# A state-space and attention layer: angle tables counted in turns, scores and softmax placed ahead of the state groups

**Profile.** How to read it: one execution, slowest core, us unless ns; L and a number is a source line. 1 busy time by engine, 2 the same in 40 slices (tenths; PEclk the granted TensorE clock), 3 DMA queues, 4 the chain that set the end, 5 groups by cost and what they waited for, 6 DMA issues and landing times.

```text
span 269.8 us, 8452 instructions; the slowest of 8 cores (262.9 to 269.8 us)
## 1 busy us (share of the span) xinstructions
PE 207.5 (77%) x3360; PEld 183.1 (68%) x3360; DVE 151.3 (56%) x330; ACT 95.0 (35%) x186; POOL 85.9 (32%) x98
## 2 busy tenths in 40 slices
PE   5668999977494969783976648757878686699992
PEld 5668999977294958683766648657666564587870
DVE  0598879899789868999912002043433343245442
ACT  1791950009667243227040500014522232133331
POOL 1182577999999782643400000000000000000000
PEclk9789999997689599999599795979989998978888
DMA  5999977679902999545999999999999999500001
GB/s 137 298 314 316 336 253 172 282 110 284 361 10 61 303 304 323 163 142 126 276 315 354 321 349 338 326 298 312 332 323 323 342 336 301 199 6 2 4 2 39
DMA packets 19495, 63.35 MB, mean 235 GB/s; under 512 B 2304, under 2 KB 3456, under 8 KB 19200
## 3 DMA queue, kind: packets, MB, share of 16 engines
q1 hardware_dynamic: 18880, 62.02, 73.0%
q10 hardware_dynamic: 576, 0.79, 1.1%
HBM read 61.59 MB, written 1.21 MB: 233 GB/s over the span
## 4 chain that ended last, share of the span: by engine, by line
PE 36%; DVE 31%; issue 16%; ACT 9%; DMA 3%; SPq 2%; DVEq 1%; ACTq 0%
PE ps L1058 17%; PE ps L1266 7%; PE ps L1068 7%; DMA wur<-w_u 3%; DVE scan L842 2%; DVE wul L684 2%; PE ps L1201 2%; PE ps L1106 1%; DVE w_im L694 1%; ACT red L560 1%; DVE u_s L768 1%; DVE tmpn L675 1%; DVE sm L694 1%; DVE scan L835 1%; DVE mod L830 1%
## 5 line engine op out<-in xcount | busy, mean ns | idle before, releaser
L1058 PEld LDWEIGHTS ps<-z,raw 128*64 128x64 f32 x1408 | 52.2, 150 | 24.2 <-issue 24.1
L1058 PE MATMUL ps<-z,raw 128*64 128x66 f32 x1408 | 52.5, 236 | 12.7 <-issue 12.4
L654 ACT ACTIVATE cv<-ut,cols 128x64 f32<-128x64 f32 x44 | 17.0, 433 | 39.3 <-DVE ut L953 39.3
L1266 PE MATMUL ps<-raw,act 128*64 128x512 f32 x88 | 25.6, 640 | 2.1 <-issue 1.3
L996 PE MATMUL ps<-x,wuh 128*128 128x264 f32 (+1 forms) x128 | 21.3, 310 | 6.4 <-DVE x L681 3.7
L962 DVE SCALAR_TENSOR_TENSOR cv<-ut,cols,cv 128x64 f32<-128x64 f32 x88 | 21.2, 282 | 6.6 <-ACT cv L654 5.6
L953 DVE TENSOR_TENSOR ut<-ps,nv 128x132 f32<-128x132 f32 x22 | 6.5, 295 | 32.1 <-PE ps L1058 31.9
L996 PEld LDWEIGHTS ps<-x,wuh 128*128 128x128 f32 x128 | 18.9, 210 | 7.1 <-issue 7.1
L1058 PE MATMUL ps<-xw,raw 128*64 128x66 f32 x576 | 23.1, 242 | 0.6 <-issue 0.6
L1058 PEld LDWEIGHTS ps<-xw,raw 128*64 128x64 f32 x576 | 21.1, 155 | 3.1 <-issue 2.9
L1120 PE MATMUL ps<-vh,x 128*128 128x256 f32 x80 | 16.5, 302 | 0.0
(11 more groups left out here) (221 smaller groups left out, 387.8 us busy)
## 6 DMA issues: line engine op xcount, KB each, us to landing
raw<-w_stream SPq DMA_DIRECT2D x100, 512.0 KB, 11.5
xraw<-x_seq SPq DMA_DIRECT2D x8, 265.0 KB, 8.2
wur<-w_u SPq DMA_DIRECT2D x8, 256.0 KB, 8.5
kr<-w_kv SPq DMA_DIRECT2D x1, 1024.0 KB, 14.8
vr<-w_kv SPq DMA_DIRECT2D x1, 1024.0 KB, 17.3
u_turn<-u_s SPq DMA_DIRECT2D x1, 928.0 KB, 7.3
uc<-u_turn SPq DMA_DIRECT2D x8, 116.0 KB, 5.2
bt<-scan_bt SPq DMA_DIRECT2D x1, 512.0 KB, 5.3
```

The source lines that it names most:

```text
L654: act.activation(cv[f % 2][:, part], ut[f % 2][:, part, 0:OWN], ACT.Identity, bias=cols[:, C_CB + t:C_CB + t + 1], scale=cols[:, C_CW + t: ...
L1058: ins = pe.matmul(out[part], w_[:, k, part], x[:, k, :], start=k == 0, stop=k == KD - 1)
L1266: ins = pe.matmul(ps[PARTS[half], DOWN_BANK, :], hidden[:, k, :], w_[:, half * D // 2:(half + 1) * D // 2], start=False, stop=k == KF - 1, ...
```

**Starting point.**

- time, three runs: 270.02 us median (269.14 to 271.31)
- the profiled execution: 271.31 us, span 269.8 us on its slowest core
- spans of the eight cores: 262.9 to 269.8 us
- busy: PE, DVE, ACT, POOL: 207.5, 151.3, 95.0, 85.9 us
- mean granted TensorE clock, that core: 0.884 of full speed
- moved by DMA: 63.35 MB, mean 235 GB/s

**Reference program.**

```python
q, k, v, u, gates = split(xn @ w_in)
q, k = rmsnorm per head (4 heads of 64)
z = q.k / 8; log_keep = where(mask, log_sigmoid(-z), 0)      # strictly causal
attn = exp(z + reverse cumulative sum of log_keep) @ v
abar = exp(lam * step); x_t = abar * x_(t-1) + bbar @ u_t    # complex, 32 groups x 64 states
y = Re(C x) + d * u
g = gelu(y); ssm = g * sigmoid(g @ w_glu + b_glu)
h = h + (sigmoid(gate_a) * (attn @ w_attn) + sigmoid(gate_s) * (ssm @ w_ssm)) @ w_o
up = causal depthwise conv of width 3 over rmsnorm(h) @ w_up
h = h + (silu(gate_f) * val_f) @ w_down
```

**Change tried.** The angle tables are kept as a number of turns. ScalarE forms index times rate with 16 `Copy` activations for each table (`turns`), VectorE takes the nearest whole number away in two operations (`less_whole`) where it had six, and the factor of two pi goes into the scale of `Sin`. The table of the window angles comes first now. Each wide table operation of VectorE works on 928 or 1056 elements a row, as before. The clearing of `u_m` goes from GpSimd to VectorE.

The norms of q and k come earlier on all engines, v's tiles turned around them. TensorE then does all scores before the first `window_inputs`, and softmax and attention run between the state groups, where they stood behind them. Gate units are spread over the waits, none is left behind the output of the states, and slots of the stream are opened in three steps (2, 3 and 8 units).

```diff
-OPENED = {34: 10, 46: 3}
+AT_SCORES, AT_VALUES, AT_STATES = 34, 36, 42
+OPENED = {AT_SCORES: 2, AT_VALUES: 3, AT_STATES: 8}
...
-                if i == min(OPENED):
+                if i == AT_SCORES:
+
+                    sp.wait_ge(z_ps, 1)
+                if i == AT_VALUES:
+
+                    sp.wait_ge(av_ps, 1)
+                if i == AT_STATES:
                     sp.wait_ge(st_read, KS)
                     sp.wait_ge(bu_ps, KS)
-                    sp.wait_ge(z_ps, 1)
-                if i == max(OPENED):
-
-                    sp.wait_ge(av_ps, 1)
...
                 input_map(r)
             pool.wait_ge(v_ps, KT)
...
+            def turns(i):
+
+                rate, ang, first, count = ((S_THT, sinw, K_NI, W), (S_PHT, w_im, K_CI, NC))[i]
+                act.wait_ge(tab_rate, i + 1)
+                for n in range(PAIRS):
+                    ins = act.activation(ang[:, n, :], const[:, first:first + count], ACT.Copy,
+                                         scale=s(rate)[:, n:n + 1])
+                ins.then_inc(tab_turns, 1)
+
             def table(i):
-                ang, co = ((w_im, w_re), (sinw, cosw))[i]
+                ang, co = ((sinw, cosw), (w_im, w_re))[i]
                 act.wait_ge(tab_ang, i + 1)
                 link(act.activation(co[:], ang[:], ACT.Abs))
-                act.activation(co[:], co[:], ACT.Sin, scale=-1.0, bias=halfpi[:])
-                act.activation(ang[:], ang[:], ACT.Sin).then_inc(tab_sin, 1)
+                act.activation(co[:], co[:], ACT.Sin, scale=-TURN_BELOW, bias=halfpi[:])
+                act.activation(ang[:], ang[:], ACT.Sin, scale=-TURN_BELOW).then_inc(tab_sin, 1)
             def win_out(n):
...
+
+                act.wait_ge(v_ps, min(i // 2 * 2 + 2, KT))
+                act.activation(v[:, i, :], ps[:, 4 + i // 2, (i % 2) * SBW:(i % 2 + 1) * SBW], ACT.Copy,
+                               scale=rv[:, 2 * i:2 * i + 1]).then_inc(v_set, 1)
+
+            def rate(r_, mean):
+
+                link(act.activation(r_, mean, ACT.Ln))
+                act.activation(r_, r_, ACT.Exp, scale=-0.5).then_inc(kr_a, 1)
+
+
+            win_out(0)
+            table(1)
+            act.wait_ge(kss_v, 1)
+            rate(sq[0][:], acc[:])
+            rate(sq[1][:], nv[:])
+            act.wait_ge(q_set, 1)
+            act.activation(qs[:, 0], qT[:].rearrange("p t q -> p (t q)"), ACT.Square).then_inc(qsq_set, 1)
+            act.wait_ge(rv_set, 1)
+            for i in range(3):
+                v_out(i)
+            act.wait_ge(kss_v, 2)
+            rate(qs[:, 0], qs[:, 1])
+            win_out(1)
+            v_out(3)
...
-
-            for t in range(2):
-                act.wait_ge(k_set, t + 1)
-                act.activation(sq[t][:], kT[:, t, :], ACT.Square).then_inc(ksq_set, 1)
-            act.wait_ge(rv_set, 1)
-
-            def v_out(i):
-
-                act.wait_ge(v_ps, min(i // 2 * 2 + 2, KT))
-                act.activation(v[:, i, :], ps[:, 4 + i // 2, (i % 2) * SBW:(i % 2 + 1) * SBW], ACT.Copy,
-                               scale=rv[:, 2 * i:2 * i + 1]).then_inc(v_set, 1)
-
-            def rate(r_, mean):
-
-                link(act.activation(r_, mean, ACT.Ln))
-                act.activation(r_, r_, ACT.Exp, scale=-0.5).then_inc(kr_a, 1)
-
-
-            v_out(0)
-            win_out(0)
-            act.wait_ge(kss_v, 1)
-            rate(sq[0][:], acc[:])
-            rate(sq[1][:], nv[:])
-            table(1)
-            v_out(1)
-            v_out(2)
-            act.wait_ge(q_set, 1)
-            act.activation(qs[:, 0], qT[:].rearrange("p t q -> p (t q)"), ACT.Square).then_inc(qsq_set, 1)
-            win_out(1)
-            v_out(3)
             v_out(4)
             act.wait_ge(um_zero, 1)
...
-            rate(qs[:, 0], qs[:, 1])
-            for n in range(2, 2 * KS):
-                win_out(n)
...
-                    gates_out(0)
-            gates_out(1)
-
-
             act.wait_ge(z_ps, 1)
             zs = ps[:, 0:KT, 0:HW]
             link(act.activation(aw[:], zs, ACT.Abs))
             link(act.activation(aw[:], aw[:], ACT.Exp, scale=-1.0))
+            win_out(2)
             act.activation(aw[:], aw[:], ACT.Ln, bias=1.0).then_inc(z_ln, 1)
-            gates_out(2)
+            win_out(3)
+            gates_out(0)
+            gates_out(1)
             act.wait_ge(suf_ps, 1)
             act.activation(aw[:], zs, ACT.Exp).then_inc(prob_set, 1)
+            win_out(4)
             act.wait_ge(av_ps, 1)
             for h in range(2):
                 part = slice(DH * h, DH * h + DH)
                 ins = act.activation(att[part], ps[part, AV_BANK, 0:HW]
                                      .rearrange("p (t two q) -> p two t q", two=2, q=W)[:, h], ACT.Copy)
             ins.then_inc(at_set, 1)
+            for n in range(5, 2 * KS):
+                win_out(n)
+            gates_out(2)
+            gates_out(3)
             act.wait_ge(y_sum, 1)
             act.activation(yg[:], yg[:], ACT.Gelu_apprx_tanh).then_inc(yg_set, 1)
...
+                    dve.tensor_scalar(s(S_THT), s(S_TH), 1.0 / TWO_PI, None, ALU.mult).then_inc(tab_rate, 1)
                 elif part == 5:
...
-                shape = [P, PAIRS, count]
-                idx = const[:, first:first + count].unsqueeze(1).broadcast_to(shape)
-                link(dve.tensor_tensor(ang[:], rate.unsqueeze(2).broadcast_to(shape), idx, ALU.mult))
-                rounded(n[:], ang[:])
-                less_turns(ang[:], n[:], (CW1, CW2 + CW3))
-                dve.tensor_scalar(ang[:], ang[:], PI_BELOW, -PI_BELOW, ALU.min, ALU.max).then_inc(tab_ang, 1)
+            def less_whole(i):
+
+                ang, n = ((sinw, cosw), (w_im, w_re))[i]
+                dve.wait_ge(tab_turns, i + 1)
+                link(dve.tensor_scalar(n[:], ang[:], ROUND_MAGIC, None, ALU.add))
+                dve.scalar_tensor_tensor(ang[:], n[:], ROUND_MAGIC, ang[:], ALU.subtract, ALU.subtract)\
+                   .then_inc(tab_ang, 1)
             for k in range(KD):
...
                                       rb[:, c0:c1].rearrange("p (c j) -> p c j", j=T8), ALU.mult)
                 dve.tensor_tensor(u_w[:, r, :], tile(PRE, L), rb[:, PRE:L], ALU.mult).then_inc(u_set, 1)
+            rates(5)
...
+            dve.wait_ge(rv_ps, 1)
+            dve.tensor_copy(rv[:], ps[:, 7, 0:2 * KT]).then_inc(rv_set, 1)
             kv_low(3)
-            rates(5)
-            dve.wait_ge(const_in, 16)
...
                     ins = dve.tensor_tensor(kT[:, t, c0:c1], ps[:, 2 * t + part, 0:c1 - c0], rb[:, c0:c1],
                                             ALU.mult)
                 ins.then_inc(k_set, 1)
-            dve.wait_ge(rv_ps, 1)
-            dve.tensor_copy(rv[:], ps[:, 7, 0:2 * KT]).then_inc(rv_set, 1)
-            angles(sinw, cosw, s(S_TH), K_NI, W)
+            less_whole(1)
             dve.wait_ge(kss_ps, 1)
             for t, c0, c1, bank, col in KSS_CUTS:
                 ins = dve.tensor_scalar((acc, nv)[t][:, c0:c1], ps[:, bank, col:col + c1 - c0], EPS, None, ALU.add)
             ins.then_inc(kss_v, 1)
-            dve.wait_ge(tab_sin, 2)
-            for t_ in (w_re, w_im):
-                link(dve.tensor_tensor(t_[:], t_[:], w_dec, ALU.mult))
+            dve.wait_ge(used, U_Q + 2)
+            dve.tensor_copy(qT[:], tiles_of(0, 0, 2)).then_inc(q_set, 1)
             link(dve.tensor_scalar(s(S_N)[:, 0:1], cols[:, C_QG:C_QG + 1], DH ** -0.5, None, ALU.mult))
...
                                          ALU.mult).then_inc(kn_set, 1)
             k_out(0, acc)
-            dve.wait_ge(used, U_Q + 2)
...
                 scanned(r, scan[:, :, pair_cols(r), :]).then_inc(pool_scan, 1)
-            into_window(0)
-
-            dve.wait_ge(kss_ps, 2)
-            dve.tensor_scalar(qs[:, 1], ps[:, 0, 0:W2], EPS, None, ALU.add).then_inc(kss_v, 1)
             dve.wait_ge(kss_v, 2)
...
+            dve.wait_ge(v_ps, KT)
+            dve.memset(u_m[:], 0.0).then_inc(um_zero, 1)
             dve.wait_ge(tab_sin, 3)
-            turned_back(0)
-            into_window(1)
-            turned_back(1)
-            scan_for_pool(0)
-            into_window(2)
-            turned_back(2)
-            scan_for_pool(1)
-            turned_back(3)
-            into_window(3)
-            scan_for_pool(2)
+            for t_ in (w_re, w_im):
+                link(dve.tensor_tensor(t_[:], t_[:], w_dec, ALU.mult))
+            into_window(0)
...
+            turned_back(1)
+            scan_for_pool(1)
+            into_window(2)
+            turned_back(2)
+            scan_for_pool(2)
+            into_window(3)
+            turned_back(3)
             link(scanned(KS - 1, mod[:, 0]))
             turned_on(KS - 1)
-
-
-            dve.wait_ge(y_ps, 1)
-            for r in range(KS):
-                ins = dve.scalar_tensor_tensor(yg[:, r, :], u_w[:, r, :], cols[:, C_D + r:C_D + r + 1],
-                                               ps[:, 7, r * W:(r + 1) * W], ALU.mult, ALU.add)
```

(162 more changed lines are left out.)

**Predicted.** VectorE was taken to bound 50 to 126 us, then a serial softmax chain; 13 us less table work plus overlap, against 8 and 4 us of waits, gave 10 us less slips of one or two: 261.5 us, range 255 to 268.

**Effect.** Run time went down by 4.8%.

The changed kernel takes 256.74 us (256.27 to 258.19), the kernel before in the same measurement 269.62 us: a ratio of 0.9519, 95% interval 0.9484 to 0.9554. Measured a second time, the same two programs gave 0.9687 (0.9633 to 0.9741), at 259.45 us; which chip the first measurement ran on is not known, so that the two chips differed is not shown. Times and ratios here leave out the executions in which the cores of one die ran at a lower clock and the kernel took over 1% longer. The predicted 261.5 us was too careful for the first measurement; both medians lie in the range.

What follows compares the result with a forecast made beforehand.

Steps and rivals of the forecast that it cites:

- VectorE holds the kernel from 50 to 126 us.: Stretch ahead of the softmax: VectorE is what holds the kernel, busy 23.96 of 26 us in the last state groups.
- The table work itself: Angle tables on VectorE: four operations fewer for each table, 6 to 7 us a table, 13 us in all.
- Idle before the softmax: In the changed kernel VectorE stands idle before the softmax's logarithm, an estimated loss of 8 us.
- the last two state groups: They wait for TensorE and ScalarE's copies behind the attention product, a loss of some 4 us more.
- the sum was forecast near 138 us: End of the sum that feeds the gelu: near 138 us, where it was 147.84 us before.
- The overlap: The softmax chain, 11.75 us from 126.40 to 138.15 us before the change, now has state groups beside it.
- The feared loss: All states but the first queue behind the softmax, their 28 us start only after 115 us; time 273 us.
- The end part is passed on: GLU, projections and FFN behind the gelu's sum, about 122 us, stay unchanged, so an earlier start is passed on.
- The weight stream: The stream of weights gets its slots no later than before and does not bind; no size given.

**Why the prediction was right, and which terms were off.**

**The cause of the gain.** The sum that feeds the gelu ends 11.8 us earlier on the median core (146.4 to 134.6 us), and the median time fell by 12.9 us, from 269.62 to 256.74 us. Two things bring it together: the tables leave VectorE's queue while k's and q's norms move to the front of every queue, and softmax with attention runs beside the state groups instead of behind them. With the tables changed alone, the sum ended at 142.5 us (3.9 us gained) and the kernel took 266.5 us against 270.92 us; with the new order alone and the old tables it ended at 142.2 us (4.2 us gained) and the kernel took 263.0 us. At the sum, both together bring 3.7 us more than the two added up. In the whole time that does not show: 1.6% and 2.9% alone, 4.8% together in the first measurement and 3.1% in the second. With tables and early norms but softmax behind the states the sum ended at 140.1 us, so the overlap, with the order of TensorE and the places of the gate units that go with it, is worth 5.5 us of the 11.8; the overlap by itself was not tested.

**"VectorE holds the kernel from 50 to 126 us."** This was the step that failed, though the direction came out right. It holds it from 50 to 60 us and, but for 2.2 us at q's norm, from 75 us on. Between 60 and 75 us the chain ran from VectorE over ScalarE, where a sine table and 16 exponentials (3.85 us, and 1.28 us for a table load) stood ahead of the squares of k, to TensorE's k means, and VectorE waited 2.3 us for those. The prediction counted 13 us of work taken from VectorE and did not see that without a new order on ScalarE it comes back as waiting: with the tables changed alone, that wait grew from 2.3 to 13.3 us. The real change moves the squares ahead of the exponentials, which the prediction did not name. That the saving counted in full in the end was luck in part: it hangs on an order that the forecast did not reckon with.

**The table work itself.** Forecast were 13 us less, from 6 to 7 us a table; the groups of VectorE give 20.5 us before and 6.0 us after, 14.5 us less. The forecast's own prices, 1.4 us and three times about 2 us, add up to 7.4 us a table and 14.8 us in all: the prices were right, the sum of them was too small.

**Idle before the softmax.** The prediction feared 8 us of idle VectorE before the softmax's logarithm and 4 us for the last two state groups. Measured were 3.8 us and 1.6 us. These two terms are 6.6 us too large and the main reason why the sum was forecast near 138 us and came at 134.7 us on the slowest core. Against them stand costs that were not foreseen: q's norm and its scaling take 6.7 us on VectorE where they took 2.8 us, the wait for k's means grew from 2.3 to 4.2 us, and k's norm waits 1.9 us for ScalarE. So the forecast came as near as it did because errors on both sides cancelled in part.

**The overlap.** That the softmax chain hides beside the state groups was right, and with TensorE's order it is nearly half of what was gained ahead of the sum. VectorE's wait at the gelu's sum fell from 11.3 to 0.3 us. The feared loss, states that start only after 115 us and a time of 273 us, did not come: the first two groups were through VectorE by 111.7 us, since their chunk and window inputs stand ahead of the attention product in TensorE's queue.

**The end part is passed on.** Forecast was that about 122 us behind the sum stay as they are, since TensorE is busy there to the end. On the slowest cores it took 122.0 us before and 120.5 us after, on the median core 119.6 and 116.8 us. An earlier start was passed on in full, and 1.5 to 2.9 us came on top. Why, is open: one gate unit (152.27 to 154.91 us on the slowest core) is no longer in it, but it stood in a wait for VectorE's product behind the GLU.

**The weight stream.** Forecast was that it does not bind. Ahead of the gelu's sum that holds: with all 13 slots that other buffers give free opened late the sum ended at 134.4 us. Nor was a weight waited for anywhere: each unit landed at least 14.6 us before its use. With half of the slots late the time was 260.36 us against 259.45 us for the changed kernel on the same chip, which their intervals don't tell apart. For all of them late, 260.07 us on another chip, it is open whether time is lost behind the sum: the end part took 123.4 us there, and the changed kernel took 116.8 us and, at a lower clock, 118.5 us.

**What to carry to other kernels.**

Before work is taken off the busiest engine, find in each stretch the wait that ends last there; here a wait of 2.3 us in the middle of a stretch that looked like VectorE's was the sign: 11 of the 14.5 us came back as idle time until ScalarE's queue was reordered too. A serial chain over three engines should start as early as its inputs allow and have independent groups behind it in every queue, also in the one that has nothing to do with it. And a change that moves small operations earlier should look at what the other engines do there, and be measured more than once if one per cent matters.

**What the hardware showed that was not expected.**

**VectorE beside GpSimd.** Moved from 97 to 78 us, the same small operations became three times as long. Before, on core 2, with an operation of one input on 64x256 on GpSimd beside them:

```profile
97.02 0.85 POOL L470 TENSOR_SCALAR cpad<-g_tmp 64x256 f32<-64x256 f32 x1 [0.16 <-POOL g_tmp L390]
97.12 0.45 DVE L675 TENSOR_TENSOR qs<-qs 128x132 f32<-128x132 f32 x1
97.67 0.30 DVE L676 SCALAR_TENSOR_TENSOR qs<-qs 128x132 f32<-128x132 f32 x1
```

After, on core 3, with GpSimd's products on rows of 512 beside them:

```profile
78.81 1.30 DVE L689 TENSOR_TENSOR qs<-qs 128x132 f32<-128x132 f32 x1
80.21 1.14 DVE L690 SCALAR_TENSOR_TENSOR qs<-qs 128x132 f32<-128x132 f32 x1
```

```profile
78.70 1.26 POOL L394 TENSOR_TENSOR g_in<-g_in,g_tmp 128x512 f32<-128x512 f32 x1
80.10 1.10 POOL L394 TENSOR_TENSOR g_in<-pw,braw 128x512 f32<-128x512 f32 x1
```

Each VectorE operation with two inputs from SBUF ends within 0.2 us of the end of a GpSimd operation. With the old tables and the new order, where the same operations run at 89 us behind those products and beside the clearing of a buffer, they take 0.3 us each. The Trainium skill ("SBUF — State Buffer", section "SBUF: two separate sides") states that a VectorE operation with two SBUF inputs and a GpSimd operation that reads SBUF take the port pair that they share as an exclusive lock for the whole instruction, and that the other one waits. By that rule the trace agrees beside GpSimd's products: 1.30 us, where the same operation took 0.30 us beside the clearing, which reads nothing. Beside GpSimd's operation of one input it does not: that one also reads SBUF and ran from 97.02 to 97.87 us, but the VectorE operation that began at 97.12 us ended at 97.57 us, without waiting for it. There the measurement decides: 0.15 us were lost, not the rest of the instruction.

**The granted clock.** In the profile of the first measurement the changed kernel was granted 0.89 to 0.92 on the eight cores, in that of the second 0.83 to 0.84, though the kernel before got 0.90 to 0.93 in its three fastest runs beside it. The lower clock cost less than it looks: the gelu's sum came 1.4 us later on the median core and the end part took 1.7 us longer. On core 5 TensorE was busy 97.61 us behind the gelu's sum instead of 90.55 us, but that part took only 0.65 us longer (116.21 against 115.56 us), because its idle time shrank from 25.01 to 18.60 us. The chip alone does not set it: in one of the four executions of the second measurement cores 0 and 1 were granted 0.93 and 0.92 and took 248.4 and 251.1 us, while the other six had 0.83 to 0.84 and took 251.6 to 257.5 us. What makes the changed kernel lose clock was not found.
